# Packed output weights for the last two pairs, later stick exponentials, earlier bias vectors, and a second bank for the sparse tiles

### What does this kernel compute?

```python
h = rmsnorm(x, norm_mix_g) * (1 + sc_a) + sh_a
proj = h @ w_in
# four mixers of four heads each: 256 columns, that is two pairs of heads per mixer
o_a = diff_attention(...)              # pairs 0, 1
o_b = forgetting_attention(...)        # pairs 2, 3
o_c = stick_breaking_attention(...)    # pairs 4, 5: exp(log_beta + tail) @ v
o_d = native_sparse_attention(...)     # pairs 6, 7: compressed, selected and window keys
mixed = concatenate([o_a, o_b, o_c, o_d], axis=-1) @ w_out
x = x + gt_a * mixed
h = rmsnorm(x, norm_ffn_g) * (1 + sc_m) + sh_m
x = x + gt_m * conv_ffn(h, ...)
```

### What was edited?

The rows of the output weights that belong to pairs 6 and 7 are loaded as two packed tiles, each holding two 128-row steps of four output tiles, in place of eight small ones. `mixed_rest` takes their matmuls on three banks in turn. The splits of the first two feed-forward tiles stand inside the additions into x, and that of the third inside the normalisation. In the stick blocks ScalarE's last exponential becomes a step of its own ("weight") and stands later in the list than VectorE's "norm". The four bias vectors come every three groups in place of every six. `mixed 1` and the `phi` tiles take bank 1, the other tiles beside the sparse units bank 0. A few gaps in the list change by one or two groups.

```diff
-            out += PROJ + BESIDE + [("mixedb", o) for o in range(KT)]
+            out += PROJ + BESIDE + [("mixedb", h) for h in range(2)]
...
-TILE.update({("mixedb", o): TILE["mixed", o] for o in range(KT)})
-PART = {"mixed": (0, 6), "mixedb": (6, KT)}
+MIXED_BANK = [2, 0, 1, 2, 0, 1, 2, 0]
+PART = {"mixed": (0, 6)}
...
+SPARSE_OTHER = [("mixed", 1)] + [("phi", j) for j in range(N_PHI)]
+NSA_BANK = 1
...
-    BANK[_name] = 2 if _name in THIRD else 0 if _name in BESIDE else _turn
+    BANK[_name] = 2 if _name in THIRD else int(_name in SPARSE_OTHER) if _name in BESIDE else _turn
...
-    beside = {24 + 6 * j + 4: [("vector", j)] for j in range(4)}
+    beside = {24 + 3 * j + 3: [("vector", j)] for j in range(4)}
...
+    def weights(u, q):
+        return [("weight", u, q)] if u == 1 else []
...
-                 [("pv", u, 1)] + scores(n, 1) + norm(n, 0), second_map(n, 1) + [("turn", u, 3)],
+                 [("pv", u, 1)] + scores(n, 1) + norm(n, 0), second_map(n, 1) + weights(n, 0) + [("turn", u, 3)],
                  [("pv", u, 2)] + scores(n, 2) + norm(n, 1),
-                 second_map(n, 2) + [("pv", u, 3)] + pair + scores(n, 3) + norm(n, 2),
-                 second_map(n, 3) + ([("onorm", u)] if UNITS[u][0] == "diff" else []) + norm(n, 3)]
+                 second_map(n, 2) + weights(n, 1) + [("pv", u, 3)] + pair + scores(n, 3) + norm(n, 2),
+                 second_map(n, 3) + weights(n, 2) + ([("onorm", u)] if UNITS[u][0] == "diff" else []) + norm(n, 3)]
...
+        out.extend(weights(n, 3))
...
-        out.extend(scores(0, q) + (norm(0, q - 1) if q else []))
+        out.extend(scores(0, q) + (norm(0, q - 1) if q else []) + ([("weight", 0, q - 2)] if q > 1 else []))
         groups(3)
-    out.extend(norm(0, 3))
-    groups(12)
-    values(0, [2, 2, 4, 2, 4, 2, 4, 4, 7])
-    values(1, [1, 1, 3, 1, 3, 1, 4, 4, 8])
+    out.extend(norm(0, 3) + [("weight", 0, 2)])
+    groups(8)
+    out.append(("weight", 0, 3))
+    groups(4)
+    values(0, [2, 2, 4, 2, 4, 2, 4, 4, 6])
+    values(1, [2, 1, 3, 1, 3, 1, 4, 4, 8])
...
-    values(5, [2, 2, 3, 1, 3, 1, 3, 3, len(PROJ) * KT - at[0] - 18])
+    values(5, [2, 2, 3, 1, 3, 1, 2, 5, len(PROJ) * KT - at[0] - 19])
...
-                yield from chunk(name, m.O2H, m.O2L, nk=6, ready=mixed_ready if name[1] == 0 else None)
+                ks = [2, 3, 4, 5, 0, 1] if name[1] == 0 else range(6)
+                yield from chunk(name, m.O2H, m.O2L, ks=ks, ready=mixed_ready if name[1] == 0 else None)
...
+    def mixed_rest(o):
+        name, b = ("mixedb", o // 4), MIXED_BANK[o]
+        n, bank = N[name], m.acc[b][:, :]
+        s, r = n % SPLIT, PLACE[name] % RING
+        e.wait_ge(*c.at("lo", n))
+        e.wait_ge(*c.at("acc_free", *state["acc"][b]))
+        state["acc"][b] = "mixedb", o
+        for j in range(2):
+            if o == 0:
+                mixed_ready(6 + j)
+            hi, lo = m.WH[:, s, 2 * (o % 4) + j, :], m.WL[:, r, 2 * (o % 4) + j, :]
+            e.matmul(bank, hi, m.O2BH[:, j, :], start=j == 0, stop=False)
+            e.matmul(bank, hi, m.O2BL[:, j, :], start=False, stop=False)
+            mm = e.matmul(bank, lo, m.O2BH[:, j, :], start=False, stop=j == 1)
+        mm.then_inc(*c.up("chunk_done", ("rest_done", o), *([("done", n)] if o % 4 == 3 else [])))
+
     for o in range(KT):
-        whole(chunk(("mixedb", o), m.O2BH, m.O2BL, k0=-6, ks=[6, 7], ready=mixed_ready if o == 0 else None))
+        mixed_rest(o)
...
+            if k == 2 and stage == "ffn2":
+                split_hi(N["gate2", 1])
...
-        elif what == "norm" and UNITS[which[0]][0] == "stick":
+        elif what == "weight":
             stick_normed(*which)
...
     for o in range(KT):
-        whole(chunk(("mixedb", o), lambda o=o: square_mixed(o), nk=2))
-    split_hi(N["gate2", 1])
+        if o in (0, 4):
+            split_hi(N["mixedb", o // 4] + AHEAD)
+        square_mixed(o)
...
+            if k == 4 and stage == "ffn2":
+                split_lo(N["gate2", 1])
...
     for o in range(KT):
-        whole(chunk(("mixedb", o), lambda: mixed_out(o), nk=2))
-    split_lo(N["gate2", 1])
+        if o in (2, 5):
+            split_lo(N["mixedb", o // 4] + AHEAD)
+        mixed_out(o)
...
+        if name[0] == "mixedb":
+            for i in range(4):
+                e.dma_start(m.WR[:, r, 2 * i:2 * i + 2, :], m.d["weights"][TILE["mixed", 4 * name[1] + i]][:, 6:KT, :]).then_inc(
+                    *c.up(f"landed{r}", *([("landed", place)] if i == 3 else []), by=16))
+            return
```

More of the change, by code:

```diff
@@ L729, in tensor_program @@
     half = [slice(0, 64), slice(64, P)]
-    NSA_BANK = 1 - BANK["phi", 0]
     def scores(u, q, x):
@@ L1261, in keep @@
         else:
-            bank = m.acc[1 - BANK["phi", 0]] if j else m.ob
+            bank = m.acc[NSA_BANK] if j else m.ob
             e.activation(m.O2BH[:, j, :], bank[:, :], ACT.Copy).then_inc(*c.up("o_hi", ("o_hi", 2, pair)))
@@ L2049, in mixed_out @@
     def mixed_out(o):
+        e.wait_ge(*c.at("rest_done", o))
         e.wait_ge(*c.at("x_part", o))
-        e.scalar_tensor_tensor(m.xT[:, o, :], bank_of("mixedb", o), m.MOD[:, 2 * KT + o:2 * KT + o + 1], m.xT[:, o, :],
+        e.scalar_tensor_tensor(m.xT[:, o, :], m.acc[MIXED_BANK[o]][:, :], m.MOD[:, 2 * KT + o:2 * KT + o + 1], m.xT[:, o, :],
                                ALU.mult, ALU.add).then_inc(*c.up("x_new", ("x", 5, o), ("acc_free", "mixedb", o)))
     for o in range(KT):
-        whole(chunk(("mixedb", o), lambda: mixed_out(o), nk=2))
-    split_lo(N["gate2", 1])
+        if o in (2, 5):
+            split_lo(N["mixedb", o // 4] + AHEAD)
+        mixed_out(o)
     e.wait_ge(*c.at("rb", "ffn2"))
```

### What does the profiler show before the change?

How to read it: one execution, slowest core, us unless ns; L and a number is a source line. 1 busy time by engine, 2 the same in 40 slices (tenths; PEclk the granted TensorE clock), 3 DMA queues, 4 the chain that set the end, 5 groups by cost and what they waited for, 6 DMA issues and landing times. The chain is left out here.

```text
span 2577.1 us, 29111 instructions
## 1 busy us (share of the span) xinstructions
PE 2480.2 (96%) x11057; PEld 1897.4 (74%) x11057; DVE 1387.2 (54%) x2469; ACT 924.6 (36%) x1583; POOL 163.7 (6%) x127
## 2 busy tenths in 40 slices
PE   8999999999999999999999999999889988899999
PEld 6666788868888866667888688887556555688887
DVE  5666555455544466665554555544754564655532
ACT  3345322243222233443223422222555553433321
POOL 0000000111110000100001011100000000000000
PEclk9999999999999999999999999999999999999999
DMA  4221233323333412222333233344121211233332
GB/s 146 68 66 58 74 123 119 111 82 122 116 114 128 136 64 66 66 66 74 120 117 115 82 116 122 114 127 135 50 70 50 67 58 37 86 95 98 98 118 87
DMA packets 68362, 242.15 MB, mean 94 GB/s; under 512 B 7638, under 2 KB 8918, under 8 KB 68224
## 3 DMA queue, kind: packets, MB, share of 16 engines
q1 hardware_dynamic: 66240, 234.44, 28.7%
q0 software_dynamic: 832, 3.75, 0.4%
q10 hardware_dynamic: 1152, 2.10, 0.2%
HBM read 238.12 MB, written 2.13 MB: 93 GB/s over the span
## 5 line engine op out<-in xcount | busy, mean ns | idle before, releaser
L482 PE MATMUL bank<-HH,WH 128*128 128x512 f32 x2088 | 869.5, 416 | 32.0 <-DVE HL L1403 24.3
L484 PE MATMUL bank<-HH,WL 128*128 128x512 f32 x2088 | 821.2, 393 | 0.0
L483 PE MATMUL bank<-HL,WH 128*128 128x512 f32 x2088 | 819.9, 393 | 0.0
L1377 DVE TENSOR_TENSOR WL<-WR,WH 128x1024 fp32r<-128x1024 f32 (+2 forms) x401 | 493.0, 1230 | 367.1 <-ACT WH L898 366.9
L898 ACT ACTIVATE WH<-WR 128x1024 fp32r<-128x1024 f32 (+2 forms) x401 | 415.8, 1037 | 647.7 <-PE bank L484 556.0
L482 PEld LDWEIGHTS bank<-HH,WH 128*128 128x128 f32 x2088 | 395.9, 190 | 174.4 <-issue 98.6
L483 PEld LDWEIGHTS bank<-HL,WH 128*128 128x128 f32 x2088 | 396.3, 190 | 88.4 <-issue 15.9
L484 PEld LDWEIGHTS bank<-HH,WL 128*128 128x128 f32 x2088 | 395.1, 189 | 85.1
L482 PE MATMUL bank<-FH,WH 128*128 128x512 f32 x528 | 206.6, 391 | 0.0
L484 PE MATMUL bank<-FH,WL 128*128 128x512 f32 x528 | 205.7, 390 | 0.0
L483 PE MATMUL bank<-FL,WH 128*128 128x512 f32 x528 | 205.5, 389 | 0.0
(11 more groups left out here) (288 smaller groups left out, 2731.9 us busy)
## 6 DMA issues: line engine op xcount, KB each, us to landing
WR<-in_weights SPq DMA_DIRECT2D x433, 512.0 KB, 3.5
WR<-in_weights SPq DMA_DIRECT2D x8, 384.0 KB, 3.0
xT<-in_x SPq DMA_DIRECT2D x8, 256.0 KB, 7.3
out_x<-xT ACTq DMA_DIRECT2D x8, 256.0 KB, 3.8
WINN<-bias_vectors POOLq DMA_DIRECT2D x1, 1824.0 KB, 7.3
STRIP<-bias_vectors POOLq DMA_DIRECT2D x1, 1024.0 KB, 6.9
WR<-in_weights SPq DMA_DIRECT2D x8, 128.0 KB, 2.3
AUX<-in_aux SPq DMA_DIRECT2D x1, 768.0 KB, 9.5
```

The source lines that it names most:

```text
L482: e.matmul(bank, hi, hi_x[:, k0 + k, :], start=first and k == ks[0], stop=False)
L483: e.matmul(bank, hi, lo_x[:, k0 + k, :], start=False, stop=False)
L484: mm = e.matmul(bank, lo, hi_x[:, k0 + k, :], start=False, stop=last and k == ks[-1])
L1377: e.tensor_tensor(m.WL[:, r, k0:k1, :], m.WR[:, r, k0:k1, :], m.WH[:, s, k0:k1, :].bitcast(F32), ALU.subtract).then_inc(*c.up("split_lo", ...
```

### How fast was the old version?

| | |
|---|---|
| median of three runs | 2584.86 us (2580.86 to 2585.41) |
| the profiled execution's own time | 2578.88 us |
| its span in the profile | 2577.1 us |
| TensorE busy | 2480.2 us (96%) |
| VectorE busy | 1387.2 us (54%) |
| ScalarE busy | 924.6 us (36%) |
| GpSimd busy | 163.7 us (6%) |
| granted TensorE clock, mean | 0.989 |

### What happened to the run time?

Run time went down by 0.55%.

The changed kernel took 2568.35 us (median of 8 executions, 2561.32 to 2574.58) against 2583.53 us (8 executions, 2578.56 to 2585.41): ratio 0.9945, 95% interval 0.9925 to 0.9964. It is faster by about 14 us by the ratio, and by 15.2 us between the medians. Its 8 times lie in two groups, four at 2573.77 to 2574.58 us with a mean granted clock of 0.982 or 0.983 and four at 2561.32 to 2562.93 us with 0.988 or 0.989; the profiled execution, 2574.58 us, is of the first group.

What follows compares the result with a forecast made beforehand. The stage after the second block's projections was taken to end on TensorE, so time out of its idle stretches reaches the end. Terms 11 + 6 + 2 = 19 us, from 2584.9, gave 2566 us, range 2557 to 2577.

Steps and rivals of the forecast that it cites:

- The packing: From first product of the last two pairs to the feed-forward part, 31.5 us: products end near 2192, feed-forward starts 11 us earlier.
- the squares of x and their sum on GpSimd: Last stage before the averaging: they trail the products by one or two steps, to about 2193.
- The part behind the averaging: From the first averaging matmul to the feed-forward part: 7.9 us before, which stays.
- The stick blocks: Later exponential and closer bias vectors give back about 6 of 11.9 us of TensorE waits, the rest becoming other waits.
- The sparse banks: Second bank of the sparse tiles removes up to 4.0 us of waits for the addition into x; 2 counted.
- The other side: Across the attention order, delayed exponentials and earlier bias vectors cost over 20 us, giving about 2590 us; slower 0.03.

### Why was the prediction right, and where its sum was off?

**The main cause.** The forecast was 2566 us, a gain of 19 us; the measured median was 2568.35 against 2583.53, a ratio of 0.9945 (0.9925 to 0.9964). Most of the gain is the packing of the last two pairs' output weights: with it alone the kernel took 2569.73 us against 2580.16 (ratio 0.9965), and the stretch from the first product of those pairs to the feed-forward part fell from 31.5 to 22.2 us. What was gained ahead reached the end: from the feed-forward part's first product to the end it took 365.3 to 365.4 us in seven of the eight profiled executions, and 364.4 in that of the packing on two banks alone.

**How near the total came is in part luck.** No execution took 2566 us: four of the eight took 2561.32 to 2562.93 us and four 2573.77 to 2574.58, and the median lies between the two groups. Of the three terms, 11 + 6 + 2 us, two were too large and one too small, as below. Up to the feed-forward part the changed kernel gained 17.1 us in an execution whose clock fell only for short times; in one of the slower group 11.0 us of that were lost to a long stretch of low clock, for which the sum had no term.

**How the packing works.** Before, every 128 x 512 tile went round a loop of 3.02 us. VectorE added into x (0.74), ScalarE squared (0.63) and split the next small weight tile (0.40), and VectorE's subtraction (1.30) stood in front of its next addition. The four ran one after the other without a gap. From the kernel before, one turn of the loop:

```profile
2191.06 0.74 DVE L2051 SCALAR_TENSOR_TENSOR xT<-bank,MOD,xT 128x512 f32<-128x512 f32 x1
2191.88 0.63 ACT L1314 ACTIVATE SCR<-xT 128x512 f32<-128x512 f32 x1 [2.08 <-issue]
...
2192.42 0.40 ACT L898 ACTIVATE WH<-WR 128x256 fp32r<-128x256 f32 x1
...
2192.59 1.29 POOL L2115 TENSOR_TENSOR QS<-QS,SCR 128x512 f32<-128x512 f32 x1 [1.73 <-ACT SCR L1314]
...
2192.85 1.30 DVE L1377 TENSOR_TENSOR WL<-WR,WH 128x256 fp32r<-128x256 f32 x1 [1.05 <-ACT WH L898]
...
2194.08 0.74 DVE L2051 SCALAR_TENSOR_TENSOR xT<-bank,MOD,xT 128x512 f32<-128x512 f32 x1
```

Before, six small subtractions and two of full tiles stood in the stretch; with the packing there are two, both of full tiles, and TensorE runs through. The bank was only the echo of that loop: with the packing alone, on two banks in place of three, the stretch took 20.7 us (one execution).

**The packing was put at 11 us and gave 9.3.** The step that was off: the squares of x and their sum on GpSimd were to trail the products by one or two steps, so that the averaging matmuls would follow 12.7 us after the first product. They followed after 14.9. GpSimd's additions, which had stood 3.02 us apart, now ran back to back, and set the pace themselves. From the changed kernel:

```profile
2188.28 3.53 POOL L2148 TENSOR_TENSOR QS<-QS,SCR 128x512 f32<-128x512 f32 x2 [11.38 <-ACT SCR L1342]
2192.06 4.96 POOL L2148 TENSOR_TENSOR QS<-QS,SCR 128x512 f32<-128x512 f32 x3 [0.25 <-ACT SCR L1342]
2197.29 2.67 POOL L2148 TENSOR_TENSOR QS<-QS,SCR 128x512 f32<-128x512 f32 x2 [0.27 <-ACT SCR L1342]
```

Seven additions in 11.7 us (2188.28 to 2199.96), of 1.59 us on average where they had taken 1.28; two full-tile subtractions of VectorE, of 1.85 and 2.26 us, ran beside them. The part behind the averaging was put at 7.9 us and took 7.3.

**The stick blocks were put at 6 us and gave 2.3 there, 3.3 up to the output projection.** These are the figures of the kernel with the later exponentials and earlier bias vectors alone. The forecast took 6 of 11.9 us of TensorE's two longest waits there as recoverable, the rest becoming other waits. ScalarE's waits for the log weight did fall, from 15.2 to 4.5 us. But from 1795 to 1925 us, which holds both stick blocks, TensorE's waits beside the ones that stayed were 6.4 + 5.5 + 0.9 + 0.8 + 0.6 = 14.2 us before and 3.7 + 3.5 + 2.5 + 2.1 = 11.8 after: the bias vectors now pass the shared bank earlier, and TensorE stands for a projection's eviction, a value copy and a stick weight instead. So 2.4 us of 14.2 went, and the term that failed is the share that becomes other waits. In the time of the whole kernel this part alone gave a ratio of 0.9981 (0.9972 to 0.9991).

**The sparse banks were put at 2 us and gave 5 in their stretch, which the clock took back in some executions.** The stretch runs from the first product of the output projection to the compressed keys' overlap product, and holds the phi tiles, whose matmuls have 128 and 64 columns. In the kernel with the second bank and the new order of the first mixed tile alone, a bank wait of 2.75 us and a wait of 1.17 us for the diff pair were gone, and the stretch shrank from 58.5 to 53.4 us; behind it 2.1 us were lost again, where the clock was lower than before (0.79 against 1.00 from 2140 to 2150 us). The forecast counted neither the second wait nor the clock. In the profiled execution of the changed kernel the clock fell in front of the phi tiles, after TensorE had stood 2.06 us for a softmax step, and stayed at 1.2 GHz until about 2135 us; the stretch took 64.4 us. In another execution of the same kernel it fell at the same place, came back some 3 us later, and the stretch took 53.4. These 11.0 us are nearly all of the 11.2 us between the spans of the two executions, and about the distance between the two groups of times, 2574 and 2562 us. The Trainium skill, "TensorE: Matmul & The Clock Gate", section "What's actually happening", says that the gate passes either half or all of the clock; the windows agree, with 0.50 and 1.00 in whole stretches and values between only where the clock changed.

With the second bank and the new order alone three of ten executions lay about 6 to 10 us above the slowest of the others, at a clock of 0.981 to 0.983, and the ratio was 0.9995 (0.9982 to 1.0008). In the kernel before and in those with only the packing or only the stick blocks, no execution with a known clock was below 0.985. So by the times the long falls came with this part. The fall itself did not: in the kernel before, behind the bank wait of 2.75 us, the clock was 0.66 over the 5 us from 2094 us, in front of matmuls of 512 columns. What decides in one execution how long it lasts is open: with a mixed tile moved between the phi tiles none of five executions fell deep (2564.08 us, 2563.45 to 2567.78), but there the clock rose while narrow matmuls ran, so narrow matmuls alone do not hold it down.

**The other side.** The way to a slower kernel was that later exponentials and earlier bias vectors would hold up the shared bank by over 20 us. With those alone the kernel was 3.3 us faster up to the output projection; new waits for other steps came, the longest of 3.7 us, but in all TensorE stood 11.8 us there in place of 14.2. Nothing of 20 us was seen.

### What carries over to other kernels?

A wait for a bank can be the echo of a loop through two other engines: add up that loop's instructions before adding banks; here packing the small weight tiles broke it, and a third bank gave nothing (20.7 us on two banks, 22.2 on three). When a stage's pace is raised, look for the next engine in line and count its work back to back, as GpSimd's seven additions here. And a wait of TensorE is a place where the clock can fall, as here behind waits of 2.04 to 2.75 us in four traces: time more than one execution before a gain there is believed.

### What had not been expected of the hardware

An instruction on one engine held up one on another. VectorE's small subtraction took 0.43 us when GpSimd was idle and 1.30 beside one of its additions, from the kernel before:

```profile
2180.24 0.43 DVE L1377 TENSOR_TENSOR WL<-WR,WH 128x256 fp32r<-128x256 f32 x1
...
2189.57 1.29 POOL L2115 TENSOR_TENSOR QS<-QS,SCR 128x512 f32<-128x512 f32 x1 [1.74 <-ACT SCR L1314]
...
2189.83 1.30 DVE L1377 TENSOR_TENSOR WL<-WR,WH 128x256 fp32r<-128x256 f32 x1 [1.05 <-ACT WH L898]
```

The subtraction that began 0.26 us into the addition ended 0.27 us after it. The Trainium skill, "SBUF — State Buffer", section "SBUF: two separate sides", says that VectorE, in an instruction with two SBUF inputs, and GpSimd, in one that reads SBUF, take a shared pair of ports as an exclusive lock, whoever comes first; these rows agree. In the changed kernel two additions into x, whose second tensor is a bank, ran beside GpSimd's additions (from 2188.14 and 2192.22 us) and kept their 0.75 us.

And a faster TensorE made the next step slower. With the packing alone on three banks it stood 3.84 us ahead of the averaging, and the first two matmuls of the averaging took 2.05 us; on two banks it stood 1.81, and they took 1.10, at a granted clock of 0.66 against 1.00 in the 5 us from 2194. From the averaging to the feed-forward part that was 7.32 against 5.82 us.
